# A transformer block's prologue with whole conditioning rows, tokens turned before modulation, and gate values normalised behind the first merge

### Which function is being tuned?

```python
def adaln(cvec, w, b):
    return jnp.split(jax.nn.silu(cvec) @ w + b, 6, axis=-1)

def modulate(h, shift, scale):
    return h * (1.0 + scale) + shift
...
sh1, sc1, g1, sh2, sc2, g2 = adaln(c[:, None, :], ada_w[l], ada_b[l])
csh1, csc1, cg1, csh2, csc2, cg2 = adaln(c_ctx[None, None, :], ada_w[l], ada_b[l])
h_ctx = modulate(rmsnorm(ctx, norm_w[l, 0]), csh1, csc1)       # 256 context tokens
h_lat = modulate(rmsnorm(x, norm_w[l, 0]), sh1, sc1)           # 1024 tokens, 1024 channels
s_f, s_b = context_states(h_ctx, w_in[l], lb_f, lb_b, zero_state)
y_lat, _, _ = token_mix(h_lat, s_f, s_b, lat_chunks, *mix_params)   # h @ w_in, three branches, merge
x = x + g1 * rmsnorm(y_lat, norm_w[l, 1])
m_lat = expert_choice_moe(modulate(rmsnorm(x, norm_w[l, 2]), sh2, sc2), router_w[l], exp_w13[l], exp_w2[l])
x = x + g2 * rmsnorm(m_lat, norm_w[l, 3])
```

### Which lines change?

- The 2048 conditioning columns are loaded as eight pieces of 1 MB (whole 8 KB rows, one for each k), and PE accumulates four banks over k. The stationary operand still has two columns, one for each conditioning vector. The bias is no longer loaded as rows but as 16 rows of 128 that are turned with the small vectors.
- Between the pieces, the token tiles are normalised one by one and turned unmodulated. Modulation happens later in place, for each channel block k, together with the split; the first z products of `i` and `ff` ("zm") run k by k as blocks come ready.
- Context is normalised and turned behind the first two z units, and its products come apart ("zc").
- Five weight buffers stand ahead instead of three for the first units; `ga` of head 0 moves ahead of the first head's level 1, and parts of "prepare" move between projections.
- "vv_norm" moves from before the first merge to behind it, and the "mix" steps move behind merges 1 to 3.

```diff
-    steps += [("ada_cols", n) for n in range(4)] + [("ada_turn",)]
-    steps += [("norm_s", 0), ("norm_s", 1), ("norm_x", 0), ("norm_s", 2), ("norm_x", 1),
-              ("h_split", 1), ("norm_x", 2), ("h_split", 2), ("h_split", 0)]
+    steps += [("ada", k) for k in range(3)] + [("x_norm", 0), ("x_norm", 1), ("x_turn", 0), ("x_turn", 1)]
+    for k in range(3, 6):
+        t = 2 * k - 4
+        steps += [("ada", k), ("x_norm", t), ("x_norm", t + 1), ("x_turn", t), ("x_turn", t + 1)]
+    steps += [("ada", 6), ("ada", 7)]
+    steps += [("ada_turn",), ("modulate",), ("h_split",)]
 
...
-    steps += [("z", "i", 0, 0), ("z", "i", 0, 1)] + z_units(0)[:2] + [("v_turn", 0)] + z_units(0)[2:6]
-    steps += [("prepare", 0, part) for part in range(3)]
+    steps += [("zm", "i", 0, 0), ("zm", "ff", 0, 0), ("c_norm", 0), ("c_norm", 1), ("zm", "i", 0, 1), ("c_turn",)]
+    steps += [("zm", "ff", 0, 1), ("zc", "i"), ("zc", "ff"), ("z", "fb", 0, 0), ("z", "fb", 0, 1), ("z", "q", 0, 0)]
+    steps += [("prepare", 0, 0), ("z", "q", 0, 1), ("prepare", 0, 1), ("v_turn", 0), ("z", "ga", 0, 0), ("prepare", 0, 2)]
...
-        gate = [("z", "ga", h - 1, kh) for kh in range(2)] if h else []
-        steps += [("level", h, 0)] + ([("v_turn", h)] if h else []) + [("level", h, 1), fill[0]]
+        gate = [("z", "ga", h - 1, kh) for kh in range(2)] if h > 1 else []
+        steps += [("level", h, 0), ("v_turn", h) if h else ("z", "ga", 0, 1), ("level", h, 1), fill[0]]
...
-    steps += [("o_split", 0, g) for g in range(4)] + [("combine", g) for g in range(4)] + [("vv_norm",)]
+    steps += [("o_split", 0, g) for g in range(4)] + [("combine", g) for g in range(4)]
...
-        steps += [("merge", q)] + [("mix", q, j) for j in range(2) if q < 4]
+        steps += [("merge", q)] + ([("vv_norm",)] if q == 0 else [])
+        steps += [("mix", g, j) for g in {1: (0,), 2: (1, 2), 3: (3,)}.get(q, ()) for j in range(2)]
...
         hcT = r_c[:].rearrange("p (k t) -> p k t", k=NK)
 
-        wslot = [r[:, s * BLK:(s + 1) * BLK].rearrange("p (k n) -> p k n", k=NK) for r in (r_w, r_v) for s in range(2)]
...
 
-        xbuf = [r_a[:, 0:4096].rearrange("p (t n) -> p t n", t=4), r_b[:, 0:4096].rearrange("p (t n) -> p t n", t=4),
-                r_a[:, 4096:8192].rearrange("p (t n) -> p t n", t=4)]
-        adar = r_oa[0:2, 0:2048]
-        adab = r_oa[0:2, 2048:4096]
...
         wz = place("wz", AT_V + 4096 + Z_RAW * PART, 2 * Z_PAIRS * PART, F32R)
-        wz_hi = [wz[:, 2 * u * PART:(2 * u + 1) * PART].rearrange("p (k n) -> p k n", k=4) for u in range(Z_PAIRS)]
-        wz_lo = [wz[:, (2 * u + 1) * PART:(2 * u + 2) * PART].rearrange("p (k n) -> p k n", k=4) for u in range(Z_PAIRS)]
+        wz_first = place("wz_first", AT_B + 2048, 4 * PART, F32R)
+        wz_two = [w[:, 2 * u * PART:2 * (u + 1) * PART].rearrange("p (s k n) -> p s k n", s=2, k=4)
+                  for w, n in ((wz_first, 2), (wz, Z_PAIRS)) for u in range(n)]
...
+        def z_stream(name, h, j):
+            return S2 if j == 2 and h == 0 and name in ("i", "ff") else G
...
+        def pair_of(i):
+
+            return i if i < 2 else 2 + (i - 2) % Z_PAIRS
+
+        def h_parts():
+
+            return [(0, slice(0, HALF)), (0, slice(HALF, T))] + [(k, slice(0, T)) for k in range(1, NK)]
 
...
-            sp.dma_start(adab[:, :], ada_b[0:1, 0:2048].to_broadcast([2, 2048])).then_inc(d_mod, 16)
-            for n in range(SLOTS):
-                sp.dma_start(wslot[n], ada_w[0, :, n * HALF:(n + 1) * HALF].rearrange(
-                    "(p k) n -> p k n", k=NK)).then_inc(w_full[n], 16)
-            for t in range(NTC):
-                sp.dma_start(xbuf[0][:, t, :], ctx_in[0, t * P:(t + 1) * P, :]).then_inc(d_x[0], 16)
...
+            def load_ada(k):
+                sp.dma_start(ada_at[k], ada_w[0, :, 0:2048].rearrange("(p k) n -> p k n", k=NK)[:, k, :]).then_inc(ada_full[k], 16)
+
+            def load_x(t):
+                sp.dma_start(xbuf[t], x[0, t * P:(t + 1) * P, :]).then_inc(d_x[t], 16)
+
...
+            for k in range(3):
+                load_ada(k)
+            load_x(0)
+            load_x(1)
+            load_ada(3)
+            load_x(2)
+            load_x(3)
+            load_ada(4)
+            for t in range(4, NT):
+                load_x(t)
+            for k in range(5, NK):
+                load_ada(k)
+            for i in range(Z_RAW):
+                load_z(i)
+            for t in range(NTC):
+                sp.dma_start(xbuf[NT + t], ctx_in[0, t * P:(t + 1) * P, :]).then_inc(d_x[NT + t], 16)
...
-                elif kind == "ada_cols":
-                    w = wslot[st[1]]
-                    pe.wait_ge(w_full[st[1]], 16)
-                    bank = claim(G, st)
-                    pe.wait_ge(csilu_ready, 2)
-                    for k in range(NK):
-                        mm = nc.tensor.matmul(bank[0:2, :], csilu[:, :, k], w[:, k, :], start=(k == 0), stop=(k == NK - 1))
-                    mm.then_inc(G.full, 1)
+                    pe.wait_ge(d_small, 48)
+                    turn(bank[:, 0:32], small, 32).then_inc(G.full, 1)
+                elif kind == "ada":
+                    k = st[1]
+                    if k == 0:
+                        pe.wait_ge(csilu_ready, 2)
+                    pe.wait_ge(ada_full[k], 16)
+                    for n in range(4):
+                        bank = G.bank(("ada_row", n)) if k else claim(G, ("ada_row", n))
+                        mm = nc.tensor.matmul(bank[0:2, :], csilu[:, :, k], ada_at[k][:, n * HALF:(n + 1) * HALF],
+                                              start=(k == 0), stop=(k == NK - 1))
+                        if k == NK - 1:
+                            mm.then_inc(G.full, 1)
                 elif kind == "ada_turn":
                     bank = claim(G, st)
-                    pe.wait_ge(*G.drained(("ada_cols", 3)))
-                    for m in range(16):
-                        mm = turn(bank[:, 2 * m:2 * m + 2], adar[:, m * P:(m + 1) * P], 2)
+                    for n in range(4):
+                        pe.wait_ge(*G.drained(("ada_row", n)))
+                        for m in range(4 * n, 4 * n + 4):
+                            mm = turn(bank[:, 2 * m:2 * m + 2], ada_row[:, m * P:(m + 1) * P], 2)
                     mm.then_inc(G.full, 1)
-                elif kind == "norm_x":
-                    g = st[1]
-                    nt = NTC if g == 0 else 4
-                    pe.wait_ge(x_normed, g + 1)
+                elif kind == "x_turn":
+                    t, stream = st[1], turn_stream(st)
+                    pe.wait_ge(x_normed, t + 1)
+                    for j in range(2):
+                        bank = claim(stream, st + (j,))
+                        for k in range(4):
+                            mm = turn(bank[:, k * P:(k + 1) * P], xbuf[t][:, (4 * j + k) * P:(4 * j + k + 1) * P])
+                        mm.then_inc(stream.full, 1)
+                elif kind == "c_turn":
+                    pe.wait_ge(x_normed, NT + NTC)
+                    for j in range(4):
+                        stream = (L, S2)[j // 2]
+                        bank = claim(stream, st + (j,))
+                        for k in range(2):
+                            for t in range(NTC):
+                                mm = turn(bank[:, k * TC + t * P:k * TC + (t + 1) * P],
+                                          xbuf[NT + t][:, (2 * j + k) * P:(2 * j + k + 1) * P])
+                        mm.then_inc(stream.full, 1)
+                elif kind == "zm":
+                    _, name, h, kh = st
+                    i = z_index[("z",) + st[1:]]
+                    u = pair_of(i)
+                    pe.wait_ge(z_lo_done, i + 1)
+                    keys = [("zj", name, h, j) for j in range(2)]
+                    mb = [G.bank(key) if kh else claim(G, key) for key in keys]
+                    for k in range(4):
+                        kx = 4 * kh + k
+                        w_hi, w_lo = wz_hi[u][:, k, :], wz_lo[u][:, k, :]
+                        for j in range(2):
+                            cut = slice(j * HALF, (j + 1) * HALF)
+                            pe.wait_ge(h_lo_done, kx + 2 if kx else j + 1)
+                            nc.tensor.matmul(mb[j][:], w_hi, h_hi[:, kx, cut], start=(kx == 0), stop=False)
+                            nc.tensor.matmul(mb[j][:], w_hi, h_lo[:, kx, cut], start=False, stop=False)
+                            mm = nc.tensor.matmul(mb[j][:], w_lo, h_hi[:, kx, cut], start=False, stop=(kx == NK - 1))
+                            if kx == NK - 1:
+                                mm.then_inc(G.full, 1)
+                elif kind == "zc":
+                    name = st[1]
+                    key = ("zj", name, 0, 2)
+                    bank = claim(S2, key)
                     for k in range(NK):
-                        bank = claim(G, st + (k,))
-                        for t in range(nt):
```

(186 more changed lines are left out.)

176 lines of the change are left out of this document (76 added, 100 removed).

### Where does the old version spend its time?

One profiled execution on the slowest core, in us unless ns is written; L12 is line 12 of the kernel. 1 busy time (PEld: TensorE's weight loads), 2 busy tenths in 40 slices (PEclk: granted clock), 3 DMA queues, 4 the chain that ended last, 5 costly groups with the idle time before them and its releaser, 6 DMA issues.

```text
span 1848.8 us, 21526 instructions
## 1 busy us (share of the span) xinstructions
PE 1670.9 (90%) x8101; PEld 1388.4 (75%) x8101; DVE 1076.1 (58%) x1198; ACT 782.6 (42%) x945; POOL 274.0 (15%) x254
## 2 busy tenths in 40 slices
PE   6497999999999999999999989709999999999990
PEld 1487898888887878888878868608888888888870
DVE  1506455464523263253454455477898898898865
ACT  2533334343322321121121143317777777777752
POOL 0002202011000000011111110051221231231203
PEclk9698999999999999999999999859999999999995
DMA  8030101010112111234344423457999999999975
GB/s 317 12 120 29 29 24 35 24 30 23 41 35 74 42 50 46 63 91 140 98 126 137 138 103 137 147 216 286 393 394 399 393 395 397 388 397 397 391 288 193
DMA packets 151737, 325.29 MB, mean 176 GB/s; under 512 B 8930, under 2 KB 71026, under 8 KB 151666
## 3 DMA queue, kind: packets, MB, share of 16 engines
q1 hardware_dynamic: 147060, 307.56, 45.2%
q0 software_dynamic: 4608, 16.78, 3.6%
HBM read 299.14 MB, written 25.17 MB: 175 GB/s over the span
## 4 chain that ended last, share of the span: by engine, by line
PE 80%; DVE 11%; DMA 4%; ACT 2%; issue 2%; POOL 1%; SPq 0%; DVEq 0%; ACTq 0%; POOLq 0%
PE bank L1001 10%; PE bank L1003 10%; PE bank L1002 9%; PE bank L738 5%; PE bank L739 5%; PE bank L740 5%; PE bank L915 5%; PE bank L916 5%; PE bank L917 5%; PE bank L691 3%; DMA r_v<-in_w_in 3%; PE bank L793 2%; PE bank L706 2%; PE bank L938 1%; PE bank L764 1%
## 5 line engine op out<-in xcount | busy, mean ns | idle before, releaser
L1737 DVE TENSOR_TENSOR w_lo<-r_w,w_hi 128x2048 fp32r<-128x2048 f32 x186 | 424.4, 2290 | 61.7 <-ACT w_hi L1308 61.6
L1308 ACT CAST w_hi<-r_w 128x2048 fp32r<-128x2048 f32 x186 | 356.3, 1916 | 88.2 <-PE bank L1003 88.2
L1001 PE MATMUL bank<-w_hi,m_x 128*128 128x512 f32 x512 | 206.1, 402 | 0.0
L1003 PE MATMUL bank<-w_hi,m_x 128*128 128x512 f32 x512 | 200.9, 392 | 0.0
L1002 PE MATMUL bank<-w_lo,m_x 128*128 128x512 f32 x512 | 200.5, 392 | 0.0
L1413 DVE TENSOR_TENSOR wm<-r_v,wm 128x512 fp32r<-128x512 f32 x72 | 58.3, 814 | 199.5 <-ACT wm L1086 199.4
L1086 ACT CAST wm<-r_v 128x512 fp32r<-128x512 f32 x72 | 43.6, 620 | 296.0 <-DMA r_v<-in_w_in 206.7
L738 PE MATMUL bank<-h_hi,wz 128*128 128x512 f32 x384 | 156.6, 408 | 9.5 <-DVE wz L1406 9.5
L915 PE MATMUL bank<-h_hi,wm 128*128 128x512 f32 x384 | 153.1, 399 | 0.0
L739 PE MATMUL bank<-h_lo,wz 128*128 128x512 f32 x384 | 152.3, 397 | 0.0
L740 PE MATMUL bank<-h_hi,wz 128*128 128x512 f32 x384 | 151.8, 395 | 0.0
(11 more groups left out here) (305 smaller groups left out, 3267.4 us busy)
## 6 DMA issues: line engine op xcount, KB each, us to landing
r_w<-in_exp_w SPq DMA_DIRECT2D x192, 1024.0 KB, 7.7
r_v<-in_w_in SPq DMA_DIRECT2D x112, 256.0 KB, 3.0
r_c<-in_ada_w SPq DMA_DIRECT2D x16, 1024.0 KB, 5.4
r_v<-in_w_branch SPq DMA_DIRECT2D x24, 256.0 KB, 6.3
r_w<-in_ada_w SPq DMA_DIRECT2D x2, 2048.0 KB, 11.4
r_v<-in_ada_w SPq DMA_DIRECT2D x2, 2048.0 KB, 19.7
moe<-r_w SPq DMA_DIRECT2D x8, 512.0 KB, 4.0
r_v<-in_x SPq DMA_DIRECT2D x8, 512.0 KB, 5.1
```

The lines of the kernel that those rows point to most:

```text
L1001: nc.tensor.matmul(bank[:], x_hi, whi[to][:, k, cut], start=first, stop=False)
L1003: mm = nc.tensor.matmul(bank[:], x_lo, whi[to][:, k, cut], start=False, stop=last)
L1308: nc.scalar.copy(whi[slot(u)], raw[slot(u)]).then_inc(hi_done, 1)
L1737: nc.vector.tensor_tensor(wlo[slot(u)], raw[slot(u)], whi[slot(u)].bitcast(F32), ALU.subtract).then_inc(lo_done, 1)
```

### How fast was the old version?

| | |
|---|---|
| time, median of 3 runs | 1848.98 us (1848.34 to 1850.92) |
| the profiled execution | 1850.58 us, its span 1848.8 us |
| PE busy | 1670.9 us, 90% |
| DVE / ACT / POOL busy | 1076.1 / 782.6 / 274.0 us |
| mean granted PE clock | 0.949 |

### Faster or slower?

New time over old: 0.9771, so faster.

The changed kernel takes 1806.82 us (median of 4 runs, 1804.37 to 1808.17) against 1848.97 us for the kernel before on the same chip: a ratio of 0.9771, with a 95% interval from 0.9759 to 0.9782. That is 42 us less. The profiled execution has a span of 1806.0 us, 42.8 us under the 1848.8 us of before. TensorE was busy for 1661.6 us (92%), and the mean granted clock rose from 0.949 to 0.958.

The account below looks back on a forecast made before the run. The prediction took a serial chain to bound the kernel where the change acts. 30 us by the end of the four units, 4 for head 0 and 1 for normalisation made 35, less 1 for loads: 1815 us, range 1806 to 1827.

Parts of the forecast that it names:

- The first z product 34 us earlier: Ahead of the first z product: with turns between conditioning pieces, it starts near 53 us instead of 87.3 us, 34 us earlier.
- 4 us given back while the blocks are split: First four z units, context included: splits and a context wait of some 3 us leave 30 us gained of 34 us.
- 4 us from head 0's preparation, net of filler taken away: Head 0: preparation overlaps projections, removing the 5.1 us wait ahead of L782 and some gap before it; 4 us net.
- 1 us, at most 3.4 us, for normalising gate values behind the first merge: First merge: normalising behind it removes at most the 3.4 us wait ahead of L915; 1 us counted.
- 1 us off for loads that crowd: Loads: crowding takes 1 us off the summed gain of 35 us.
- The way in which the time could have ended slower: Conditioning and four units: PE, broken by waits, keeps the lower clock, 53 us lost against 35 saved, 1867 us; slower 0.02.

### Why was the prediction right in direction and short in size?

The forecast was 1815 us (1806 to 1827), the measured time 1806.8 us: 42 us gained against 34 us. The time lies in the range by 0.8 us only. The main mechanism was right: norms, turns and splits are taken off the serial chain ahead of the first z product. Of the five terms of the sum the smaller ones were off, and partly cancelled: 38.4 - 3.1 + 0.8 + 6.3 - 0 = 42.4 us against 34 - 4 + 4 + 1 - 1 = 34 us.

- **The first z product 34 us earlier.** It came 38.4 us earlier (48.88 against 87.31 us). The conditioning product started at 7.7 us, against 8 us forecast. I had added 3 us of waits for norms between its pieces; there were none. While PE made the piece from 21.51 to 25.03 us, the first tile of a pair was normalised (through at 24.34 us), and the second (through at 25.82 us) while PE turned the first. From the end of the product to the first z product I had 5 us, and it took 4.0 us (44.85 to 48.88 us).
- **4 us given back while the blocks are split.** The first four z units (`i` and `ff`), context included, were forecast to take 34 us, from 53 to 87 us, where they took 29.9 us before (87.31 to 117.25 us). They took 33.0 us (48.88 to 81.92 us): 3.1 us given back, 35.3 us kept. The size was right, the cause was not. I had expected PE to wait some 3 us for the context; it was busy for 32.89 of these 33.04 us. Of the 3.1 us, about 1.9 us are the sixteen turns of the context, which now stand in this stretch, and the rest is about what the lower mean clock costs (0.91 against 0.93).
- **4 us from head 0's preparation, net of filler taken away.** This was too much: 0.8 us were left (35.3 us ahead at the end of the four units, 36.1 us ahead at the first merge). The 5.1 us wait ahead of head 0's first level did vanish. But the `ga` units that fill it now had been filler in head 1 (products put where PE would wait), and there PE now waits 4.3 us for ACT, in a place where the kernel before had no such wait. 5.1 less 4.3 is 0.8 us. How well 0.8 us is known is another matter: the changed kernel profiled again reached the first merge 2.9 us earlier, with both 4.3 us waits in place, and by that profile the step brought 3.2 us (35.8 us ahead, then 39.0 us). That the missing filler opens the wait is read from its place, as no run put the units back: heads 0 and 1, which have no `ga` units behind their third and fourth levels, wait 4.3 us each there; heads 2 and 3 have them and have no such wait.
- **1 us, at most 3.4 us, for normalising gate values behind the first merge.** This was the step that failed most: it brought 6.3 us, above even the bound of 3.4 us. I had looked at the wait ahead of the first branch product (3.4 us), which is for the split of the branch's input and did not move at all. The wait that the change acts on is the one of the mix product for these values, which stood in the same list of PE's waits of the kernel before:

```profile
PE bank L893 <- DVE r_b L1574: 4.4, 1, 4.4
```

The idle time also makes what comes behind it slower. The chain of waits of the kernel before, from 666 us:

```profile
666.63 4.44 DVE r_b L1574
...
671.11 2.98 PE bank L893 x16
674.10 0.43 PE bank L915
...
675.38 0.32 PE bank L915
675.69 0.23 PE bank L916
```

Sixteen small products took 2.98 us where they take 1.78 us at the full clock, and three and a half large ones took 0.43 us each where they take 0.23 us: 4.4 + 1.2 + 0.7 = 6.3 us. With the gate values alone normalised ahead of the first merge again, the stretch took 146.8 us again instead of 140.5 us.
- **1 us off for loads that crowd.** Nothing of it was seen; PE waited for no piece after the first.

The way in which the time could have ended slower, a PE kept at the low clock by waits, did not come about. The granted clock was 1.00 from 0 to 40 us, and in the prologue the first thirteen z products alone, 48.9 to 55.1 us, ran at the low clock.

**The main cause of the gain** is a serial chain that was put beneath work of PE. Before, tokens were normalised, turned, modulated and split between 41.8 and 87.3 us, one group after another, while PE was busy for only 17.2 of 45.5 us. Two things took that chain away, and each was shown by undoing it alone. Norms and turns of unmodulated tokens run beneath the conditioning product: with them behind it, pair by pair, the first z product came 21.0 us later (ratio to the kernel before 0.9866 instead of 0.9771). The products start on the first channel block and run while the others are split: with a wait for all blocks, the first z product came 14.4 us later (ratio 0.9839). The third part, 6.3 us, is the gate values. With all three undone in one kernel the time was 0.9996 of the kernel before (0.9987 to 1.0006). So they hold the whole gain, to within 2.4 us of 42, and nothing that can be measured at the end is left for the rest of the change taken together.

The 21.0 us are not only norms. With the turns alone put behind the product, the first z product came 6.0 us later: 3.0 us for a piece of conditioning weights that stood behind tokens in the queue, and 2.8 us for row copies that stood behind evictions and weight splits on DVE.

### What carries over to other kernels?

Where a long product needs only a small vector at its end, look at what in the chain behind it needs that vector at all. A turn does not, so it can be done on raw data under the product, and the modulation can be applied in place, block by block, with the consumer following.

Price a move by the wait of the instruction that reads the moved result, not by the nearest wait in the same stretch, and add the slow products behind the idle time. And ask where filler was taken from: filling one wait of 5.1 us opened one of 4.3 us a head later.

### What did the runs show of the hardware that I had not expected?

A wait of PE can cost more than its length. After 4.4 us of idle time the granted clock was 0.50 for the stretch from 672 to 674 us of the kernel before, which is 1.2 GHz, and it was 1.00 again from 676 us. Here the clock fell not in the idle time but behind it: 1.00 is still granted in the first row, in which work starts again at 671.11 us (stretches; busy time and count of PE, PEld, DVE, ACT and POOL, granted clock, DMA share, GB/s).

```profile
670.00:672.00 2.00, 0.89 (x8) 0.89 (x9) 2.00 (x3) 0.00 (x0) 0.00 (x0) 1.00 0.00 0
672.00:674.00 2.00, 2.00 (x12) 2.00 (x11) 2.00 (x5) 0.00 (x0) 0.00 (x0) 0.50 0.56 165
```

The Trainium skill, page "TensorE: Matmul & The Clock Gate", section "Part 1: The HAM clock gate (the "warmup" mystery)", gives these two levels, and says that the number of slow products varies from run to run. The traces agree: of the first z products thirteen ran at the low clock in one profile of the changed kernel and six in the other. Two profiles of the changed kernel had spans of 1806.0 and 1799.7 us: of the 6.3 us between them, 2.9 us are there at the first merge (615.9 against 613.0 us) and 5.6 us at the router's first maximum (1157.7 against 1152.1 us). The mean granted clock was 0.958 and 0.962. A difference of two single spans under some 6 us therefore says little here; milestones of one stretch said more (146.8, 147.3 and 146.8 us against 140.5 and 140.5 us).

PE made nothing but turns in the run with all turns behind the conditioning product, from 40.8 to 48.0 us, and the granted clock stayed at 1.00 throughout. PE was then idle but for small turns of 1.17 us at 50.73 us, and the clock fell between 52 and 54 us, this time with PE idle (stretches of that run):

```profile
41.00:44.00 3.00, 3.00 (x30) 3.00 (x29) 1.75 (x3) 1.76 (x3) 0.00 (x0) 1.00 0.00 0
...
46.00:48.00 2.00, 1.97 (x19) 1.73 (x16) 1.46 (x3) 1.42 (x3) 0.00 (x0) 1.00 0.03 8
...
52.00:54.00 2.00, 0.00 (x0) 0.00 (x0) 0.91 (x4) 1.41 (x2) 0.00 (x0) 0.81 0.21 64
```

Turns alone also brought the full clock back. In the kernel before, PE did nothing but turns from 42 to 87 us, and while it turned without a break from 63.03 us on, the granted clock rose (stretches of the kernel before):

```profile
64.00:66.00 2.00, 2.00 (x11) 2.00 (x10) 0.92 (x2) 0.78 (x1) 0.00 (x0) 0.50 0.00 0
66.00:68.00 2.00, 2.00 (x12) 2.00 (x11) 0.70 (x1) 1.17 (x2) 0.00 (x0) 0.54 0.00 0
68.00:70.00 2.00, 1.07 (x10) 0.84 (x8) 1.31 (x2) 2.00 (x3) 0.00 (x0) 1.00 0.00 0
```

And turns gain from the clock: in the run with norms and turns behind the product, pair by pair, twelve took 1.48 us at the full clock and 2.83 us at the low one. The Trainium skill, page "TensorE: Matmul & The Clock Gate", section "Part 4: PE-mode transpose", says that the full clock does not engage for this mode; these traces differ from it, in the rows above.
